# Side-by-side state products and turned sums that pass one bank in two portions, in a recurrent block on eight cores

**Profile.** One profiled execution on the slowest core, in us unless ns is written; L12 is line 12 of the kernel. 1 busy time (PEld: TensorE's weight loads), 2 busy tenths in 40 slices (PEclk: granted clock), 3 DMA queues, 4 the chain that ended last, 5 costly groups with the idle time before them and its releaser, 6 DMA issues.

```text
span 725.0 us, 12204 instructions; the slowest of 8 cores (722.0 to 725.0 us)
## 1 busy us (share of the span) xinstructions
PE 707.7 (98%) x4790; PEld 643.8 (89%) x4790; DVE 545.4 (75%) x917; ACT 435.8 (60%) x825; POOL 149.0 (21%) x206
## 2 busy tenths in 40 slices
PE   6998999999999999999999999999999999999996
PEld 6997989999999998998978988998889999889984
DVE  2987898989898988985578886767666756666554
ACT  4776856565656566365654865757557755665542
POOL 8205134243335335804600010100000000000000
PEclk9999999999999999999999999999999999999999
DMA  8810215131512105453333356464464766666641
GB/s 196 166 25 35 60 60 60 59 60 60 60 60 60 60 1 174 117 175 117 129 105 117 118 158 204 147 218 128 148 171 140 227 197 184 186 194 175 209 135 58
DMA packets 47929, 89.77 MB, mean 124 GB/s; under 512 B 3392, under 2 KB 10736, under 8 KB 47744
## 3 DMA queue, kind: packets, MB, share of 16 engines
q1 hardware_dynamic: 46896, 87.21, 42.2%
q0 software_dynamic: 832, 1.78, 1.0%
q10 hardware_dynamic: 144, 0.00, 0.0%
HBM read 87.93 MB, written 1.05 MB: 123 GB/s over the span
## 4 chain that ended last, share of the span: by engine, by line
PE 92%; DMA 3%; DVE 2%; ACT 1%; issue 1%; SPq 0%; DVEq 0%; ACTq 0%
PE pair L1807 28%; PE pair L1809 28%; PE pair L1808 28%; DMA raw<-in_w_in 2%; DMA xr<-in_xrows 1%; DVE kc L1282 1%; PE pair L2082 1%; PE pair L1959 1%; PE pair L2097 1%; PE pair L2175 1%; PE pair L1950 1%; PE pair L1816 0%; PE pair L2254 0%; PE pair L2156 0%; DVE px L1388 0%
## 5 line engine op out<-in xcount | busy, mean ns | idle before, releaser
L1479 DVE SCALAR_TENSOR_TENSOR w_lo<-raw,gains,w_hi 128x512 fp32r<-128x512 f32 x176 | 130.5, 777 | 42.8 <-ACT w_hi L669 42.5
L669 ACT ACTIVATE w_hi<-raw,gains 128x512 fp32r<-128x512 f32 x176 | 120.9, 718 | 60.8 <-PE pair L1809 60.8
L1807 PE MATMUL pair<-xt_hi,w_hi 128*128 128x256 f32 (+1 forms) x384 | 108.1, 281 | 0.1
L1808 PE MATMUL pair<-xt_lo,w_hi 128*128 128x256 f32 (+1 forms) x384 | 107.7, 280 | 0.0
L1809 PE MATMUL pair<-xt_hi,w_lo 128*128 128x256 f32 (+1 forms) x384 | 107.6, 280 | 0.0
L1477 DVE TENSOR_TENSOR w_lo<-raw,w_hi 128x512 fp32r<-128x512 f32 x80 | 54.9, 691 | 48.7 <-ACT w_hi L669 48.7
L669 ACT ACTIVATE w_hi<-raw 128x512 fp32r<-128x512 f32 x80 | 50.3, 631 | 54.9 <-PE pair L1809 54.9
L1807 PE MATMUL pair<-xt_hi,wk_hi 128*128 128x260 f32 x256 | 73.2, 286 | 4.0 <-DVE wk_lo L1194 3.2
L1282 DVE SCALAR_TENSOR_TENSOR kc<-u,conv_w,kc 128x256 f32<-128x256 f32 x96 | 72.1, 791 | 1.6 <-ACT kc L669 0.3
L1807 PEld LDWEIGHTS pair<-xt_hi,w_hi 128*128 128x128 f32 x384 | 72.4, 188 | 0.7 <-issue 0.2
L1808 PEld LDWEIGHTS pair<-xt_lo,w_hi 128*128 128x128 f32 x384 | 72.4, 188 | 0.3
(11 more groups left out here) (370 smaller groups left out, 1847.0 us busy)
## 6 DMA issues: line engine op xcount, KB each, us to landing
raw<-in_w SPq DMA_DIRECT2D x64, 512.0 KB, 4.7
raw<-in_w_in SPq DMA_DIRECT2D x27, 512.0 KB, 4.5
raw<-in_xt SPq DMA_DIRECT2D x24, 260.0 KB, 6.0
xr<-in_xrows SPq DMA_DIRECT2D x4, 1024.0 KB, 5.2
raw<-in_wk_x SPq DMA_DIRECT2D x8, 512.0 KB, 5.0
raw<-in_w_out SPq DMA_DIRECT2D x8, 512.0 KB, 5.2
raw<-in_wq_x SPq DMA_DIRECT2D x8, 512.0 KB, 3.7
raw<-in_wv_x SPq DMA_DIRECT2D x8, 512.0 KB, 5.0
```

The source lines that it names most:

```text
L669: return nc.scalar.activation(to, src, func, **kw)
L1479: ins = stt(out=w_lo[:, n % RING, :], in0=src, scalar=gains[:, gain, kt:kt + 1], in1=hi, op0=ALU.mult, op1=ALU.subtract)
L1807: mm(dst, left_hi, right_hi, start=start, stop=False, skip_group_check=True)
L1808: mm(dst, left_hi, right_lo, start=False, stop=False, skip_group_check=True)
```

**Old kernel.**

| | before |
|---|---|
| median of 3 runs | 728.56 us (725.7, 728.56, 776.45) |
| profiled execution: its own time | 726.68 us |
| its span, slowest core | 725.0 us (cores 722.0 to 725.0) |
| PE busy, PE weight load busy | 707.7 us (98%), 643.8 us (89%) |
| DVE, ACT, GpSimd busy | 545.4 (75%), 435.8 (60%), 149.0 us (21%) |
| PE's share of the chain that ended last | 92% |
| stage of the change (first transposes of turned sums to last state product) | 306.7 to 362.9 us of the span |

**Reference program.**

```python
u = rmsnorm(x, mix_norm_g) @ w_in          # mq, mk, mv, mo, gates, gq, gk, gv, gr
# mLSTM:  C_new = decay * C + sum_s wk_s v_s^T ;  n_new = decay * n + sum_s wk_s
# GLA:    S_new = exp(bL) * S + sum_s kw_s v_s^T
# with v = x_normed @ W_v, so that  sum_s wk_s v_s^T = (sum_s wk_s x_s^T) @ W_v
```

**Patch.** Four things. The mLSTM state product of a head takes `w_hi` and `w_lo` of its 128 columns as one right operand of 256 columns, so a head has two products (256 and 128 columns) in place of three of 128; values and rests land side by side in both banks of pair 3, and DVE adds the two halves at the end. The GLA state moves to a use of its own, `ST`, in the second bank of pair 2, and its products come ahead of the heads' ones. The turned sums then have only the first bank of pair 2: they pass it in two portions, `a` (the four head blocks, 512 columns) and `b` (the two GLA blocks, 256 columns), each filled, read by ACT and DVE and released before the other is filled. In PE's order portion `a` of the next k-tile comes where the whole block came, and portion `b` between the slab products and the state products; for k-tile 0 portion `b`, with the key sums, comes in the middle of the GQK block, and for k-tile 1 portion `a` comes after GQK and `b` after the first slabs. ACT's and DVE's orders are kept, with two short instructions for each long one.

```diff
@@ -133,9 +133,9 @@
         USES += [(f"cols{_o}", 2, 1), (f"ekT{_o}", 0, 2), (f"KT{_o}", 2, 2), (f"gates{_g}", 1, 1), (f"K23{_g}", 2, 1),
                  (f"z{_g}", 3, 1), (f"G0{_o}", 1, 1), (f"G1{_o}", 0, 1), (f"H0{_o}", 2, 1), (f"H1{_o}", 3, 1),
                  (f"H2{_o}", 1, 1), (f"H3{_o}", 0, 1)]
-USES += [("MQa", 3, 1), ("MQb", 1, 1), ("MT0", 2, 1), ("GQK", 0, 2), ("MT1", 2, 1), ("MV", 1, 2), ("GV", 0, 2),
-         ("CS", 3, 1)]
-USES += [(f"MT{_kt}", 2, 1) for _kt in range(2, KT)]
+USES += [("MQa", 3, 1), ("MQb", 1, 1), ("GQK", 0, 2), ("MV", 1, 2), ("GV", 0, 2), ("CS", 3, 1)]
+USES += [(f"MT{_part}{_kt}", 2, 1) for _kt in range(KT) for _part in "ab"]
+USES += [("ST", 2, 1)]
 USES += [("cols7", 1, 1), ("MO", 2, 2), ("pb", 1, 1), ("lv00", 3, 2), ("top", 0, 1), ("lv01", 1, 2), ("mbc", 3, 1),
          ("S0", 0, 1), ("S1", 3, 1), ("lv10", 1, 2), ("lv11", 2, 2), ("GR", 0, 2),
          ("num0", 3, 1), ("num1", 1, 1), ("o0", 2, 1), ("o1", 0, 1), ("WK0", 1, 2), ("HTa", 2, 2), ("HTb", 3, 2),
@@ -259,8 +259,8 @@
 
 
         later = ExitStack()
-        w_hi = sb("w_hi", [P, RING, COLS], F32R, later)
-        w_lo = sb("w_lo", [P, RING, COLS], F32R, later)
+        w_both = sb("w_both", [P, 2, RING, COLS], F32R, later)
+        w_hi, w_lo = w_both[:, 0], w_both[:, 1]
 
         mixing = ExitStack()
         mt_hi = sb("mt_hi", [P, 3, 768], F32R, mixing)
...
@@ -953,9 +953,10 @@
             conv_start("MQb", 1, qc, 0)
 
             def turn_high(kt):
-                use = f"MT{kt}"
-                filled(act, use)
-                run(mt_hi[:, kt % 3, :], both(use)[:, 0:768], ACT.Copy).then_inc(mt_hi_ready, 1)
+                for part, cut in (("a", slice(0, COLS)), ("b", slice(COLS, 768))):
+                    use = f"MT{part}{kt}"
+                    filled(act, use)
+                    run(mt_hi[:, kt % 3, cut], bank(use)[:, 0, 0:cut.stop - cut.start], ACT.Copy).then_inc(mt_hi_ready, 1)
 
             def highs(kt):
                 for n in range(AT_SLAB["MV", kt], AT_SLAB["MV", kt] + 4):
@@ -1528,12 +1529,13 @@
             conv_in("MQb", g, 1)
 
             def turn_low(kt):
-                use = f"MT{kt}"
-                dve.wait_ge(mt_hi_ready, kt + 1)
-                if kt == 0:
-                    copy(nst[:], both(use)[:, 6 * P:6 * P + HEADS])
-                tt(mt_lo[:, kt % 3, :], both(use)[:, 0:768], mt_hi[:, kt % 3, :].bitcast(F32), ALU.subtract)\
-                    .then_inc(free_of(use), 1)
+                for n, (part, cut) in enumerate((("a", slice(0, COLS)), ("b", slice(COLS, 768)))):
+                    use = f"MT{part}{kt}"
+                    dve.wait_ge(mt_hi_ready, 2 * kt + n + 1)
+                    if n and kt == 0:
+                        copy(nst[:], bank(use)[:, 0, 2 * P:2 * P + HEADS])
+                    tt(mt_lo[:, kt % 3, cut], bank(use)[:, 0, 0:cut.stop - cut.start],
+                       mt_hi[:, kt % 3, cut].bitcast(F32), ALU.subtract).then_inc(free_of(use), 1)
 
             def lows(kt):
                 for n in range(AT_SLAB["MV", kt], AT_SLAB["MV", kt] + 4):
@@ -1564,13 +1566,16 @@
                 ins = nc.vector.memset(a_full[c][64:, :, 0:64], 0.0)
             ins.then_inc(upper_zero, 1)
             nc.vector.memset(vext[:, :, :, HD:], 1.0).then_inc(v_ready, 1)
-            filled(dve, "CS")
-            copy(stC[:, :, 0:HD], bank("CS")[:, 0, :].rearrange("p (h n) -> p h n", h=HEADS))
-            copy(stC[:, :, HD], nst[:])
+            filled(dve, "ST")
             for r in range(2):
                 at = slice(64 * r, 64 * r + 64)
-                ins = copy(stS[at], bank("CS")[at, 1, :].rearrange("p (j r n) -> p r j n", j=2, r=2)[:, r])
-            ins.then_inc(free_of("CS"), 1)
+                ins = copy(stS[at], bank("ST")[at, 1, :].rearrange("p (j r n) -> p r j n", j=2, r=2)[:, r])
+            ins.then_inc(free_of("ST"), 1)
+            copy(stC[:, :, HD], nst[:])
+            filled(dve, "CS")
+            values_of, rests_of = (both("CS").rearrange("p (h k n) -> p k h n", h=HEADS, k=2)[:, k] for k in range(2))
+            link(copy(stC[:, :, 0:HD], values_of))
+            tt(stC[:, :, 0:HD], stC[:, :, 0:HD], rests_of, ALU.add).then_inc(free_of("CS"), 1)
 
             filled(dve, "cols7")
             copy(cols[:], bank("cols7")[:, 0, 0:20]).then_inc(free_of("cols7"), 1)
@@ -2089,46 +2094,54 @@
                                   t % 2 == 1) for t in range(4)], xt_hi, xt_lo, WIDE)
             own_hi, own_lo = xt_hi[:, :, HALO:], xt_lo[:, :, HALO:]
 
-            def turn_sums(kt):
-
-                use = f"MT{kt}"
+            def turn_sums(kt, part):
+
+                use = f"MT{part}{kt}"
                 may_fill(use)
-                for k, j in enumerate((2, 3, 4, 5, 0, 1)):
-                    ins = transpose(both(use)[:, k * P:(k + 1) * P], px[:, j, kt * P:(kt + 1) * P], ident[:])
-                if kt == 0:
+                for k, j in enumerate((2, 3, 4, 5) if part == "a" else (0, 1)):
+                    ins = transpose(bank(use)[:, 0, k * P:(k + 1) * P], px[:, j, kt * P:(kt + 1) * P], ident[:])
+                if part == "b" and kt == 0:
                     for h in range(HEADS):
-                        at = 6 * P + h
-                        ins = mm(both(use)[:, at:at + 1], key_sums[:, h * HD:(h + 1) * HD], ones[:, 0:1], start=True,
+                        at = 2 * P + h
+                        ins = mm(bank(use)[:, 0, at:at + 1], key_sums[:, h * HD:(h + 1) * HD], ones[:, 0:1], start=True,
                                  stop=True)
                 ins.then_inc(full_of(use), 1)
 
 
             pe.wait_ge(keys_added, G_OWN)
             read_out(pe, f"H3{g - 1}")
-            turn_sums(0)
-            feature_block("GQK", two_a_bank("GQK"), own_hi, own_lo)
-            turn_sums(1)
+            turn_sums(0, "a")
+            feature_block("GQK", two_a_bank("GQK"), own_hi, own_lo, kts=range(0, KT // 2))
+            turn_sums(0, "b")
+            feature_block("GQK", two_a_bank("GQK"), own_hi, own_lo, kts=range(KT // 2, KT))
+            turn_sums(1, "a")
             for kt in range(KT):
                 if 2 <= kt + 1 < KT:
-                    turn_sums(kt + 1)
+                    turn_sums(kt + 1, "a")
                 first, last = kt == 0, kt == KT - 1
                 n_mv, n_gv = AT_SLAB["MV", kt], AT_SLAB["GV", kt]
                 token_slab(n_mv, "MV", own_hi, own_lo, first, last, kt)
                 token_slab(n_gv, "GV", own_hi, own_lo, first, last, kt)
+                if not last:
+                    turn_sums(kt + 1, "b")
                 if first:
                     may_fill("CS")
-                pe.wait_ge(free_of(f"MT{kt}"), BASE[f"MT{kt}"] + 1)
+                pe.wait_ge(free_of(f"MTb{kt}"), BASE[f"MTb{kt}"] + 1)
                 t_hi_, t_lo_ = mt_hi[:, kt % 3, :], mt_lo[:, kt % 3, :]
-                s = n_mv % RING
-                for h in range(HEADS):
-                    here = slice(h * HD, (h + 1) * HD)
-                    three(bank("CS")[:, 0, here], t_hi_[:, here], t_lo_[:, here], w_hi[:, s, here], w_lo[:, s, here],
-                          first and h == 0, last)
                 s = n_gv % RING
                 for j in range(2):
                     here, cut = slice(COLS + j * P, COLS + (j + 1) * P), slice(j * 256, (j + 1) * 256)
-                    ins = three(bank("CS")[:, 1, cut], t_hi_[:, here], t_lo_[:, here], w_hi[:, s, cut], w_lo[:, s, cut],
+                    ins = three(bank("ST")[:, 1, cut], t_hi_[:, here], t_lo_[:, here], w_hi[:, s, cut], w_lo[:, s, cut],
                                 first and j == 0, last)
+                if last:
+                    ins.then_inc(full_of("ST"), 1)
+                s = n_mv % RING
+                for h in range(HEADS):
+                    here, at = slice(h * HD, (h + 1) * HD), 2 * HD * h
+                    mm(both("CS")[:, at:at + 2 * HD], t_hi_[:, here], w_both[:, :, s, here], start=first and h % 2 == 0,
+                       stop=False, skip_group_check=True)
+                    ins = mm(both("CS")[:, at:at + HD], t_lo_[:, here], w_hi[:, s, here], start=False, stop=last,
+                             skip_group_check=True)
                 if last:
                     ins.then_inc(full_of("CS"), 1)
                 elif kt % 2 == 1:
```

**Outcome.** The changed kernel takes 762.25 us (median of 8 runs, lowest 750.43, highest 809.44) against 726.87 us (8 runs): slower, ratio 1.04 with an interval of 1.0356 to 1.0445. That ratio is taken over the two runs that count as fast, 750.43 and 761.38 us (by the medians it is 1.049); in seven of the eight runs, 761.38 among them, two or more cores show a lower clock, in the profiled one (764.95 us) long ahead of the changed stage, so what follows reads single cores without that: cores 0 to 5 of the profiled execution.

The account below looks back on a forecast made before the run. PE was taken to bound the stage, busy without a gap at full clock: 14.8 us of waits, less 3.3 saved, plus 1 for split transposes, about 12 us, of which later stages return one or two; 739 us, range 731 to 744.

Parts of the forecast that it names:

- the second: Portion b of k-tile 1, after GQK: it waits behind the postponed conv taps, about 1.5 us.
- The later stages can return one or two: Behind the changed stage: of about 12 us lost, one or two come back; PE has hardly any idle time there.
- the only other side that the prediction priced: In the changed stage: ACT and DVE run ahead, waits come to nothing, 3.3 us saved remain, time 726 us.

Follow-up runs that it names:

- all waits short: Changed kernel with portions read ahead of the slabs, first portion b after six of eight GQK slabs, k-tile 1 read before the last conv taps: 735.12 us, ratio 1.0109.

**Why the prediction was wrong.**

The prediction was 739 us, within 731 to 744, about 1.5% slower; the kernel took 762.25 us, ratio 1.04, and its lowest run was 750.43. The direction and the waits were right, the size was not. The main cause: the turned sums pass one PSUM bank in two portions, `a` (the four head blocks) and `b` (the two GLA blocks), and PE waits 13.4 us in five places for VectorE to have read portion `a` before it may turn portion `b`; behind such waits TensorE's granted clock falls to 1.2 GHz, which costs another 5.1 to 12.0 us, by core. That accounts for the lowest run; the 12 us from there to the median come with cores at a low clock for long, whose cause is open.

- Where PE waits and for how long. The prediction put the first wait (portion `b` of k-tile 0 in the middle of the GQK block, behind the conv taps) at 3.6 us, the second at 1.5, and those of k-tiles 2, 4 and 6 at 4.7, 2.2 and 2.8. Measured: 3.40, 0.81, 4.54, 2.02 and 2.60, 13.4 us against 14.8. The mechanism was right and four of the five sizes within 0.2 us, read from where PE, DVE and ACT stood in the trace of before and in what order the code sends each of them; the second was put nearly twice too long. A little luck is in the first: on core 4, whose trace was read, PE arrived at 311.8 us in place of 313 and DVE had read the portion at 315.2 in place of 316.7, both early by about the same. With VectorE and ScalarE reading the even k-tiles' portions ahead of the four slabs the last three became 1.77, 0 and 0.19 us. The Trainium skill, page PSUM - Partial Sum Buffer, section PSUM bank collisions raise a hardware error, wants one bank guarded by semaphores between TensorE and its readers, whichever columns they touch; by that rule one portion cannot be filled while the other is read from the same bank. Here `b` goes into the first 256 of the 512 columns that `a` fills, so it has to wait in any case, and no run shows what happens without the guard.
- The step that failed: the sum counted every product at full clock. The prediction read the clock of before, 1.00 in this stretch, and kept it through waits that were not in that trace, so it had no term for the clock. In the changed kernel core 0 lost 5.1 us of full clock between 300 and 400 us and core 4 lost 12.0, in stretches of some 3 us or more at 1.2 GHz behind the waits. With TensorE multiplying by zeros during the waits, so that its dependences stayed and only its idle time went, core 4 kept the clock at 1.00 through the stage and spanned 736.0 us in place of 747.4; the kernel took 743.02 us, ratio 1.0239. That is close to the world of the prediction, with 13.4 us of waits and next to no loss of clock in them, and it lies within its range. The Trainium skill, page TensorE: Matmul & The Clock Gate, section Part 1: The HAM clock gate, has the clock set by how busy the engine has been recently, with half rate when idle. The trace agrees on core 4, its granted clock being 0.50 behind the long waits and 1.00 once they are filled; on core 2 it fell once, from 316 to 320 us, though the wait ahead of it was filled.
- "The later stages can return one or two": they did not. They added 1.8 us of waits of their own (0.84 for ScalarE's read of the values, 0.96 for VectorE's copies of the GLA state). ScalarE now gets portion `b` of the last k-tile 6 us before the last state product ends, where it had got the whole block 9.5 us before, and what it does behind it slides. The 0.96 us wait is there with the old products too, the 0.84 is not. Behind these two short waits the clock fell on several cores as well.
- The saving: forecast 3.3 us for the products less 1 for the split transposes. The products save what was forecast: with three products of 128 columns put back and the portions kept a k-tile without a wait takes 5.46 us, with the new products 5.05, so 3.3 us over eight. The split costs nothing visible where 1 us was counted (5.51 us before), so the net is 0.46 us per k-tile, 3.7 in all. But 1.3 us of it only lengthened the waits (12.1 us in sum with the old products), since PE came earlier to a portion that came no earlier, and 0.84 us went into the first wait behind the stage.
- The range. The sum without any return is 741 us (728.56 + 14.8 - 3.3 + 1), so the upper end of 744 left 3 us for all else; the only other side that the prediction priced was a faster one. The clock's loss differs from core to core (5.1 to 12.0 us on cores 0 to 5), and the time is that of the slowest core, so even the lowest run carries the worst of eight.
- What stays open: the account above is one of single cores and of the lowest run (750.43 us). The median lies at 762 because in most runs two or more cores have a lower clock for long. In the profiled execution cores 6 and 7 stood at 0.81 from about 90 to 240 us and lost 34 us of clock before 300 us, in code that the change leaves alone; with only the readers' order changed two cores were at 0.81 from 330 us, inside the stage, to 485. Such cores appear in 17 of 19 runs of the three kernels with long unfilled waits (the changed one, the one with the old products, the one with the readers' order changed), in 2 of 5 with all waits short, in none of 4 with the waits filled by zero products and in 2 of 15 of the kernel before. So they go with the waits, but no run shows why.

**What to carry to other kernels.**

When a change makes TensorE wait, price the wait twice: its own length from where the engines stand, and half-clock work of some 3 us or more behind it, here 5.1 us of lost clock on the best core and 12.0 on the worst of six. A buffer cut to one bank and filled in portions is paid for by the order of its readers, not by its handshake: put the reads of a portion ahead of their other work before judging the idea. The readers' order alone cut the waits from 13.4 us to 6.2, and with one block cut elsewhere and one more read moved ahead they came to 3.3; the mean span of the undisturbed cores went from 743.3 us to 734.7 and 729.5, against 723.6 before. A product that is shortened ahead of a wait gives nothing back as long as the wait stays.

**What was not expected of the hardware.**

- Short waits can bring the clock down too. Behind 0.85 and 0.96 us of idle time, with products of 4 columns between them, the clock was at 0.50 for some 7 to 10 us on five of eight cores in the kernel with all waits short. Behind its 2.02 us wait, between wide products, core 0's clock stayed at 1.00, and core 7's fell for some 3 us.
- The same program falls differently on different cores: with waits equal to within 0.01 us inside the stage, core 0 lost 5.1 us of clock and core 4 lost 12.0.
- A product with a zero operand counts as activity: 118 of them kept the clock of core 4 at 1.00 through 13 us in which nothing else was ready (on core 2 it fell once all the same, from 316 to 320 us).
